# Down projections as seven block products, with block sums on VectorE and GpSimd

## What was changed

The product is cut into 2 x 2 blocks: the left factor into token halves and into even and odd feature tiles (A11, A12, A21, A22), the weights into even and odd feature rows and the two halves of the output width. Seven products of block sums (m1 to m7, each of 11 steps of 128 features and two token blocks) take the place of eight block products. VectorE forms the sums S1 to S4 of activations in each up round; GpSimd forms the sums of weight blocks (T1, T2, T3 and the last one) from blocks that are loaded, some of them twice. High and low parts of the factors are made product by product during the down stage instead of in the up rounds. An element is a product's part of 4, 4 or 3 steps; m1 to m3 and m5 to m7 pass through the two weight slots, m4 has a place of its own. The partial results are kept and added by ScalarE and VectorE. Token blocks 0 and 1 are complete before m4; the right half of blocks 2 and 3 too, and m4 completes their left half. The steps of the boundary to the next sublayer are put in that order. The tiles of shared memory move. The diff, cut to its core:

```diff
@@ -61,7 +61,22 @@
         [("gg0", 2, "act"), ("gg1", 2, "act"), ("bg0", 4, "vec"), ("gg2", 2, "act"), ("gg3", 2, "act"), ("bg1", 4, "vec")] + \
         [(f"gd{i}", 2, "act") for i in range(4)] + [("bd0", 4, "vec"), ("bd1", 4, "vec")] + \
         [(f"wo{i}", 0, "vec") for i in range(4)]
-FFN_CHUNKS = 2 * FT // 2 + FT // 2
+FSTEPS = FT // 2
+STEPS_OF = ((0, 4), (4, 8), (8, FSTEPS))
+DOWN = (("m2", 0), ("m2", 1), ("m2", 2), ("m1", 0), ("m5", 0), ("m1", 1), ("m5", 1), ("m1", 2), ("m5", 2),
+        ("m6", 0), ("m3", 0), ("m6", 1), ("m3", 1), ("m6", 2), ("m3", 2), ("m7", 0), ("m7", 1), ("m7", 2))
+ELEMENT = {part: e for e, part in enumerate(DOWN)}
+HALVED = (("m2", 0), ("m2", 1), ("m2", 2), ("m1", 0), ("m1", 1), ("m1", 2), ("m5", 0), ("m5", 1), ("m5", 2), ("m6", 0), ("m6", 1),
+          ("m3", 0), ("m6", 2), ("m3", 1), ("m3", 2), ("m4", 0), ("m4", 1), ("m4", 2), ("m7", 0), ("m7", 1), ("m7", 2))
+HALVED_AT = {part: n + 1 for n, part in enumerate(HALVED)}
+A11, A21, A12, S2, A22, S1, S3, S4 = range(8)
+FACTOR = {"m1": A11, "m2": A12, "m3": S4, "m4": A22, "m5": S1, "m6": S2, "m7": S3}
+HIGH_AT = {"m2": A21, "m3": A11, "m4": S1, "m5": A21, "m6": A12, "m7": S4}
+SUM_BANK = {"m1": 4, "m2": 0, "m3": 1, "m4": 4, "m5": 1, "m6": 4, "m7": 4}
+DOWN_RAW, SUMS = 10, 12
+FFN_CHUNKS = 2 * FT // 2 + len(DOWN)
+FFN_SQUARED = ((0, 0), (1, 0), (0, 1), (1, 1), (2, 1), (3, 1), (2, 0), (3, 0))
+FFN_GAINED = ((0, 0), (0, 1), (1, 0), (1, 1), (2, 1), (3, 1), (2, 0), (3, 0))
 C_MIX, C_FFN2 = FFN_CHUNKS, FFN_CHUNKS + len(MIXER)
 CHUNKS = 2 * FFN_CHUNKS + len(MIXER)
 ADA_WIDTH = 256
...
+                rows = w_down[L].rearrange("(s a p) n -> a p s n", a=2, p=P)
+
+                def block(k, n, c):
+                    return rows[k][:, STEPS_OF[c][0]:STEPS_OF[c][1], n * SEQ:(n + 1) * SEQ]
+
+                def split_done(e):
+                    done = lo_split[(c1 + e) % 2]
+                    sp.wait_ge(done.sem, slot_value(done, c1 + e))
+
+                def element_done(e):
+                    done = chunk_done[(c1 + e) % 2]
+                    sp.wait_ge(done.sem, slot_value(done, c1 + e))
+
+                def summed(n):
+                    sp.wait_ge(t_sum.sem, t_sum.of(L, f * SUMS + n))
+
+                def load_raw(r, k, n, c):
+                    s = (c1 + r) % 2
+                    sp.dma_start(raw_steps(s, c), block(k, n, c)).then_inc(raw_loaded[s].sem, 16)
+
+                for r in range(3):
+                    split_done(r - 2)
+                    load_raw(r, 1, 0, r)
+                element_done(-1)
+                for c in range(3):
+                    sp.dma_start(t_sums[:, STEPS_OF[c][0]:STEPS_OF[c][1], :], block(0, 1, c)).then_inc(block_loaded[c].sem, 16)
+                    if c == 0:
+                        split_done(1)
+                        load_raw(3, 0, 0, 0)
+                split_done(2)
+                load_raw(4, 0, 0, 1)
+                split_done(3)
+                summed(1)
+                load_raw(5, 0, 0, 2)
+                split_done(5)
+                summed(2)
+                load_raw(6, 1, 1, 0)
+                element_done(5)
+                sp.dma_start(t3_raw[0][:, :, :], block(0, 0, 0)).then_inc(t3_loaded[0].sem, 16)
+                element_done(6)
+                sp.dma_start(t3_raw[1][:, :, :], block(0, 0, 1)).then_inc(t3_loaded[1].sem, 16)
+                split_done(7)
+                summed(3)
+                load_raw(7, 1, 1, 1)
+                split_done(10)
+                summed(4)
+                load_raw(8, 1, 1, 2)
+                split_done(12)
+                summed(5)
+                load_raw(9, 0, 0, 2)
+                for c in range(3):
+                    element_done((11, 13, 13)[c])
+                    sp.dma_start(last_raw[:, STEPS_OF[c][0]:STEPS_OF[c][1], :], block(1, 0, c)).then_inc(block_loaded[c].sem, 16)
...
+                def halves(product, c):
+                    pe.wait_ge(halves_low.sem, halves_low.of(L, f * len(HALVED) + HALVED_AT[product, c]))
+
+                def weights(product, c):
+                    e = ELEMENT[product, c]
+                    done = lo_split[(c1 + e) % 2]
+                    pe.wait_ge(done.sem, slot_value(done, c1 + e))
+                    return wide(w_hi, (c1 + e) % 2, c), wide(w_lo, (c1 + e) % 2, c)
+
+                def step_product(product, i, step, wh, wl):
+                    tok = slice(i * P, (i + 1) * P)
+                    low = g_part[:, FACTOR[product], step, :]
+                    return matmul3(bank[SUM_BANK[product] + 2 * i][:, :], high_part(product, step)[:, tok], low[:, tok], wh, wl,
+                                   step == 0 and product in ("m1", "m2", "m5"), step == FSTEPS - 1, product not in ("m1", "m2", "m5"))
+
+                def element(product, c):
+                    wh, wl = weights(product, c)
+                    halves(product, c)
+                    a, b = STEPS_OF[c]
+                    for step in range(a, b):
+                        for i in range(2):
+                            m = step_product(product, i, step, wh[:, step - a, :], wl[:, step - a, :])
+                    m.then_inc(chunk_done[(c1 + ELEMENT[product, c]) % 2].sem, 1)
+
+                def last_element():
+                    wh, wl = weights("m7", 2)
+                    halves("m7", 2)
+                    a, b = STEPS_OF[2]
+                    for i in range(2):
+                        for step in range(a, b):
+                            m = step_product("m7", i, step, wh[:, step - a, :], wl[:, step - a, :])
+                        m.then_inc(chunk_done[(c1 + ELEMENT["m7", 2]) % 2].sem if i else m7_begun.sem, 1)
+
+                def bottom_left():
+                    for i in range(2):
+                        pe.wait_ge(bottom_right.sem, bottom_right.of(L, 2 * f + i + 1))
+                        for step in range(FSTEPS):
+                            if i == 0 and step % 4 == 0:
+                                pe.wait_ge(last_low.sem, last_low.of(L, 3 * f + step // 4 + 1))
+                                halves("m4", step // 4)
+                            m = step_product("m4", i, step, last_hi[:, step, :], last_lo[:, step, :])
+                        m.then_inc(m4_done.sem, 1)
+                        if i == 0 and 3 * L + ui < BOUNDARIES - 1:
+                            turn_first_half(3 * L + ui + 1)
+
+                pe.wait_ge(silu_done.sem, silu_done.of(L, i0 + FT - 1))
+                pe.wait_ge(prod_done.sem, prod_done.of(L, i0 + FT - 1))
+                for c in range(3):
+                    element("m2", c)
+                pe.wait_ge(silu_done.sem, silu_done.of(L, i0 + FT))
+                pe.wait_ge(prod_done.sem, prod_done.of(L, i0 + FT))
+                for c in range(3):
+                    element("m1", c)
+                    element("m5", c)
+                pe.wait_ge(chain_kept.sem, chain_kept.of(L, 2 * f + 1))
+                for c in range(3):
+                    element("m6", c)
+                    if c == 0:
+                        pe.wait_ge(m5_kept.sem, m5_kept.of(L, 2 * f + 2))
+                    element("m3", c)
+                pe.wait_ge(chain_kept.sem, chain_kept.of(L, 2 * f + 2))
+                for c in range(2):
+                    element("m7", c)
+                last_element()
+                bottom_left()
...
+                def weights(product, c):
+                    e = ELEMENT[product, c]
+                    s = (c1 + e) % 2
+                    if product in ("m5", "m6", "m7"):
+                        act.wait_ge(t_sum.sem, t_sum.of(L, f * SUMS + {"m5": 1, "m6": 4, "m7": 7}[product] + c))
+                    else:
+                        r = c1 + {"m2": 0, "m1": 3, "m3": 6}[product] + c
+                        act.wait_ge(raw_loaded[r % 2].sem, raw_count(r, downs))
+                    act.wait_ge(chunk_done[s].sem, slot_value(chunk_done[s], c1 + e - 2))
+                    act.activation(wide(w_hi, s, c), chunk_source(c1, product, c), ACT.Copy).then_inc(hi_split[s].sem, 1)
...
+                def last_weights(c):
+                    a, b = STEPS_OF[c]
+                    act.wait_ge(t_sum.sem, t_sum.of(L, f * SUMS + 10 + c))
+                    element_done("m3", 2)
+                    if c:
+                        done = lo_split[(c1 + ELEMENT["m7", 1]) % 2]
+                        act.wait_ge(done.sem, slot_value(done, c1 + ELEMENT["m7", 1]))
+                    act.activation(last_hi[:, a:b, :], last_raw[:, a:b, :], ACT.Copy).then_inc(last_high.sem, 1)
...
+                keep_chain("m6")
+                weights("m7", 1)
+                halve("m7", 2)
+                load_root_table()
+                y_square(q, 0, 0)
+                y_square(q, 1, 0)
+                weights("m7", 2)
+                y_square(q, 0, 1)
+                y_rooted(q, 0)
+                y_square(q, 1, 1)
+                y_rooted(q, 1)
+                last_weights(0)
+                if q < BOUNDARIES - 1:
```

(239 more changed lines are left out.)

414 lines of the change are left out of this document (246 added, 168 removed).

## The computation

```python
def swiglu(u, w_up, w_down):
    gu = u @ w_up
    gate, up = gu[..., :D_FF], gu[..., D_FF:]
    return (jax.nn.silu(gate) * up) @ w_down

u = modulate(h, norm_pre[l, 0], ada[:, 0], ada[:, 1])
y = swiglu(u, ffn1_w_up[l], ffn1_w_down[l])
h = h + 0.5 * ada[:, 2][:, None, :] * rmsnorm(y, norm_post[l, 0])
```

## Baseline

| What | Before |
|---|---|
| time, median of 3 executions | 2583.99 us (2583.06 to 2584.49) |
| span of the profiled execution | 2584.2 us |
| TensorE busy | 2553.9 us, 99% |
| VectorE busy | 1392.1 us, 54% |
| ScalarE busy | 1006.3 us, 39% |
| GpSimd busy | 77.1 us, 3% |
| one load of 1 MB of down weights, issue to landing | 4.9 us |
| VectorE, ScalarE busy in 300 to 414 us (a down projection) | 48.31 and 33.56 us of 114.00 |

### Its profile

One profiled execution on the slowest core, in us unless ns is written; L12 is line 12 of the kernel. 1 busy time (PEld: TensorE's weight loads), 2 busy tenths in 40 slices (PEclk: granted clock), 3 DMA queues, 4 the chain that ended last, 5 costly groups with the idle time before them and its releaser, 6 DMA issues. The chain is left out here.

```text
span 2584.2 us, 32218 instructions
## 1 busy us (share of the span) xinstructions
PE 2553.9 (99%) x12629; PEld 2136.6 (83%) x12629; DVE 1392.1 (54%) x2140; ACT 1006.3 (39%) x1275; POOL 77.1 (3%) x61
## 2 busy tenths in 40 slices
PE   7999999999999999999999999999999999999999
PEld 6788888988877888888888888899878778888887
DVE  5788336764345567532268862386442646653323
ACT  4443225643246552222252222355442654522212
POOL 0000001300000000000000000041000000000000
PEclk8999999999999999999999999999999999999999
DMA  7776233223242227322337742232231423333222
GB/s 246 227 240 194 99 107 85 69 72 113 66 98 66 82 91 252 130 97 98 125 119 231 239 133 98 98 94 82 75 97 55 109 66 114 99 130 97 94 88 78
DMA packets 260547, 307.14 MB, mean 119 GB/s; under 512 B 18087, under 2 KB 233515, under 8 KB 260436
## 3 DMA queue, kind: packets, MB, share of 16 engines
q1 hardware_dynamic: 259376, 304.67, 36.9%
q10 hardware_dynamic: 1060, 0.91, 0.1%
HBM read 303.44 MB, written 2.45 MB: 118 GB/s over the span
## 5 line engine op out<-in xcount | busy, mean ns | idle before, releaser
L624 PE MATMUL psum<-u_hi,w_both_hi 128*128 128x512 f32 (+1 forms) x2080 | 802.6, 386 | 3.1 <-ACT silu_buf L1417 3.1
L626 PE MATMUL psum<-u_hi,w_both_lo 128*128 128x512 f32 (+1 forms) x2080 | 792.2, 381 | 0.0
L625 PE MATMUL psum<-u_lo,w_both_hi 128*128 128x512 f32 (+1 forms) x2080 | 791.6, 381 | 0.0
L1806 DVE TENSOR_TENSOR w_both_lo<-raw,w_both_hi 128x2048 fp32r<-128x2048 f32 x183 | 420.8, 2300 | 508.9 <-ACT w_both_hi L1262 508.0
L1262 ACT ACTIVATE w_both_hi<-raw 128x2048 fp32r<-128x2048 f32 x183 | 347.9, 1901 | 600.2 <-PE psum L626 599.6
L624 PEld LDWEIGHTS psum<-u_hi,w_both_hi 128*128 128x128 f32 x2080 | 392.8, 189 | 84.7 <-issue 8.4
L626 PEld LDWEIGHTS psum<-u_hi,w_both_lo 128*128 128x128 f32 x2080 | 392.5, 189 | 75.6
L625 PEld LDWEIGHTS psum<-u_lo,w_both_hi 128*128 128x128 f32 x2080 | 393.1, 189 | 71.2
L1799 DVE SCALAR_TENSOR_TENSOR ada_acc<-ada_w,cond,ada_acc 128x256 f32<-128x256 f32 x448 | 217.3, 485 | 16.0
L624 PE MATMUL psum<-w_both_hi,g_hi 128*128 128x512 f32 x576 | 224.1, 389 | 0.0
L625 PE MATMUL psum<-w_both_lo,g_hi 128*128 128x512 f32 x576 | 224.1, 389 | 0.0
(11 more groups left out here) (361 smaller groups left out, 3247.2 us busy)
## 6 DMA issues: line engine op xcount, KB each, us to landing
raw<-in_ffn_w_up SPq DMA_DIRECT2D x88, 1024.0 KB, 5.1
ada_w<-in_w_ada SPq DMA_DIRECT2D x64, 1024.0 KB, 5.0
raw<-in_w_in SPq DMA_DIRECT2D x52, 1024.0 KB, 5.2
raw<-in_ffn_w_down SPq DMA_DIRECT2D x44, 1024.0 KB, 4.9
raw<-in_w_branch SPq DMA_DIRECT2D x12, 1024.0 KB, 5.1
first_ada_w<-in_w_ada SPq DMA_DIRECT2D x8, 1024.0 KB, 13.8
raw<-in_w_out SPq DMA_DIRECT2D x8, 1024.0 KB, 4.9
raw<-in_s_w_glu SPq DMA_DIRECT2D x4, 1024.0 KB, 5.0
```

What stands on the lines that cost most here:

```text
L624: pe.matmul(dst, hi, rhi, start=first, stop=False)
L625: pe.matmul(dst, hi, rlo, start=False, stop=False)
L626: return pe.matmul(dst, lo, rhi, start=False, stop=last)
L1806: v.tensor_tensor(w_lo[s][:, :], raw[s][:, :], w_hi[s][:, :].bitcast(F32), SUB).then_inc(lo_split[s].sem, 1)
```

## Expected

TensorE was taken to bound the kernel around the change; 60 us saved less 34 us (32 us in four sublayers, 2 us at the next tiles) gave 26 us gained: 2558 us, range 2533 to 2588.

## Timing with the edit

Slower: a run takes 4.8% more time than it did.

The changed kernel takes 2707.69 us (median of 4 executions, 2704.80 to 2713.63) against 2583.61 us: ratio 1.0479, 95% interval 1.0461 to 1.0498. It is slower by 124 us where 26 us of gain were forecast.

The account below looks back on a forecast made before the run.

Parts of the forecast that it names:

- what is saved: TensorE in four sublayers' down projections: 462 products instead of 528 each, 264 fewer at 0.227 us, 59.9 us, the ceiling.
- the price of GpSimd beside VectorE: Down stage: GpSimd's sums and VectorE's splits slow each other; estimated at 3 us of stalls per sublayer.
- The strongest way to a slower kernel: GpSimd and VectorE: each sublayer's sums end over 15 us late, stalls eat all 60 us, about 2600 us; slower overall: 0.11.
- the forecast's own sum: Whole kernel: 60 us saved less 34 us, being 8 us in each of four sublayers and 2 us at the next tiles.
- The term that it named: Last product, m4: its third weight piece, split behind token block 1's norm, takes about 10 us, needed after 5.4: some 5 us.

## Review

### Why the prediction was wrong

**The main cause.** GpSimd's sums of weight blocks hold VectorE's two-input instructions back for a whole sum each, and VectorE's splits are what TensorE needs next. While both engines have work queued they take turns, one instruction for one: a half of 1024 elements that takes 1.21 us alone took up to 5.6 us, and three halves that are needed late, queued before a split that is needed at once, made a gap of 15 us on TensorE in every down projection. (No run moved these halves behind the split; that they add to the gap is read from the trace, where the chain of work that TensorE waits for runs through them for 15.1 us.) With GpSimd's sums cut to one column, and all else kept, the kernel took 2567.6 us instead of 2707.7, 0.76% faster than the kernel before instead of 4.8% slower. With GpSimd busy just as long on fills that read nothing, it took 2569.4 us. So the cause is that GpSimd's sums read SBUF beside VectorE, and neither the lateness of the sums nor VectorE's own list of work.

The Trainium skill says this in "SBUF — State Buffer", section "Who interferes with whom": a VectorE instruction with two SBUF inputs contends with a GpSimd instruction that reads SBUF, not with one that only writes. The run with fills agrees: beside them VectorE's longest half took 1.23 us. In "Summary: rules for kernel authors" of the same page the Trainium skill adds that the second to issue is fully blocked until the first finishes. The changed kernel's trace agrees: a split of 1536 that began during a sum ended 1.6 us after the sum, where alone it takes 1.74 us.

**Right: what is saved.** 264 matmuls of 0.227 us, 59.9 us, were to go. The page counts 264 fewer, and with the sums of one column TensorE was busy 48.6 us less than before (2505.3 after 2553.9). Of the other 11 us the granted clock, 0.992 after 0.994, makes about 5 us by an estimate (0.002 x 2562 us); the rest was not taken apart.

**Wrong: the price of GpSimd beside VectorE.** This is the step that failed. The prediction said that the two slow each other and put it at 3 us of stalls per sublayer, 12 us in all. TensorE waited 105.5 us for VectorE's splits, 26 us per sublayer. The row was there: a split that takes 2.29 us took 3.15 us in the mixer. It was read as a mild slowing of a third. But GpSimd's sum of 512 elements ran from 462.87 to 463.91 us, the split began at 462.91 us and ended at 466.06 us, 2.15 us after the sum, nearly its usual 2.29 us. GpSimd's next sum (start us, us), which the prediction did not look at, shows the other side:

```profile
463.99 2.97 POOL L2661 TENSOR_TENSOR tab_c<-tab_c,magic 128x512 f32<-128x512 f32 x1
```

It began during the split and ended 0.9 us after it, at 466.96 us; alone it would take 1.04 us. So each waited for the rest of one whole instruction of the other, and the new sums are four times as long: alone, one of 2048 elements took 4.62 us. Had 4.6 us been added to every VectorE instruction that meets a sum, the two slots of weights, with 1.9 + 2.3 us of split in 5.4 us, could not have held.

**Wrong: where it would show.** The strongest way to a slower kernel was named as a chain of sums that ends over 15 us late. The engines were right, the place was not, and the time of about 2600 us for that case was too low against 2707.7. The sums were hardly late: ScalarE waited for them 4.3 us in all four sublayers. VectorE's queue was: VectorE took m4's halves, which nobody needed yet, in the order of the program, with all their delay, before the split whose input was ready 13 us earlier.

**Left out: the clock.** The sum priced every matmul at 0.227 us. In the changed kernel the granted clock was 0.72 in ten microseconds of the gap and 0.59 in the next ten, in which it ends, and the first matmuls behind the gap start 0.43 us apart. Over the kernel TensorE was busy 2541.4 us where 2553.9 - 59.9 = 2494.0 us were to be expected: 47 us more. With the sums of one column it was 11 us. The long gap is a small part of the 47: the 17 matmuls that start between 1326 and 1336 us take 5.65 us where 17 x 0.227 is 3.9, so that it accounts for about 2 us in each of four sublayers. The rest lies elsewhere, some of it at shorter gaps (the granted clock was 0.66 in 1262 to 1272 us), and was not taken apart.

**Too low: the rest.** Without the 12 us for GpSimd the forecast's own sum would be 60 - 22 = 38 us gained; with the sums of one column the kernel gained 0.76% of 2584, about 20 us. That 26 is near 20 is luck: the 12 us stood in for costs that the sum did not have. The term that it named, 5 us per sublayer for the last piece of m4's weights, which is queued behind a norm, was rather too high: TensorE waited 13.0 us for m4's weights in all four sublayers of the changed kernel, 3.7 us at the longest. With the sums of one column TensorE is idle 27 us more than before: 12.5 us of that for m4's weights, 3.9 us for ScalarE's part of the next sublayer's input, 3.4 us for VectorE's last gate product before one down stage, the rest in shorter waits. None of these was tried in a run.

**What the seven products cost on other engines.** With the sums cut into pieces of 512 elements the kernel took 2644.8 us, with the sums on VectorE 2623.8. Both avoid the long holds, both are slower than before: in the first the two engines still take turns and ScalarE waits 87.4 us for sums that come late, in the second VectorE has 22,528 elements more per sublayer and ScalarE waits 86.1 us for its sums. No placement tried here that makes the sums keeps any of the 60 us.

### What to carry to other kernels

Moving elementwise work from a busy VectorE to an idle GpSimd is not free when both read from SBUF: add to every two-input VectorE instruction that can meet it the whole duration of one GpSimd instruction, and look what stands behind it in VectorE's queue. If it must be done, make the GpSimd instructions short (here worth 68 us, which still left the kernel slower than the one before). Two things more follow from the trace but were not tried: give GpSimd the stretches in which VectorE reads PSUM or rests, and queue late-needed VectorE work behind the urgent. A duration in a trace that is longer than the usual one is best taken apart against the other engines' starts and ends before it is read as a percentage.

### What the hardware showed

- VectorE and GpSimd, both with two SBUF inputs and both with work queued, take turns instruction by instruction: three VectorE instructions (1024, 1024 and 768 elements) took 15.20 us beside GpSimd's sums, where 1.21 + 1.21 + 0.95 = 3.4 us are their times without. Cutting the same sums into pieces of 512 elements brought the longest VectorE half from 5.65 to 2.32 us, so neither engine runs at a reduced rate; each waits for whole instructions of the other.
- A VectorE addition with one input from PSUM was not held: the eight additions of a kept partial result of 512 elements that ran beside a GpSimd sum in the changed kernel (L2304) took 0.69 us each, as much as those that ran after the last sum (L2318).
- GpSimd's fills do not take part: beside about 240 us of them (316.2 us of GpSimd work less the 77.1 us of the kernel before) the longest half of VectorE was 1.23 us.
- A sum of 2048 elements takes GpSimd 4.62 us alone and VectorE's subtraction of as many 2.29 us; the Trainium skill's "GPSIMD Engine Reference", section "Elementwise — side-by-side cycle accounting", has nearly the same pair for an addition of 2048 elements, 4497 and 2293 ns.
- One gap of 15 us cost TensorE more than 15 us: the granted clock had fallen by its end, and the next matmuls started 0.43 us apart instead of 0.23 until 1334 us, 4 us after the gap.
